# Weights laid out in blocks by the host, modulation gates made as columns, conv rows transposed in the first stage

**Profile.** The page is one execution under the profiler, slowest core; times in us unless marked ns, Lnnn a source line. Parts: engine busy times, 40 slices in busy tenths (PEclk is TensorE's granted clock), DMA queues, the critical chain, the costliest instruction groups (busy, mean ns, idle before and its releaser), DMA issues.

```text
span 5179.8 us, 65831 instructions; the slowest of 8 cores (5131.4 to 5179.8 us)
## 1 busy us (share of the span) xinstructions
PE 4466.4 (86%) x24647; PEld 2248.6 (43%) x24647; DVE 2296.8 (44%) x4581; ACT 1150.6 (22%) x1975; POOL 451.1 (9%) x368
## 2 busy tenths in 40 slices
PE   1128989899898899598882999999999998999998
PEld 1115446456465454243341444444444443444443
DVE  0773232333322324355783455555555555122444
ACT  0001422323323321001564222222222222000000
POOL 2310100100100100001321000000000000000000
PEclk9999999999999999799996999999999999999999
DMA  9542753755836624875667244433333442635653
GB/s 159 171 117 38 94 68 52 87 67 72 90 48 79 85 62 113 141 148 156 223 203 164 57 68 69 70 66 56 65 65 62 68 92 68 248 121 189 232 191 116
DMA packets 633099, 561.98 MB, mean 108 GB/s; under 512 B 232208, under 2 KB 580688, under 8 KB 616144
## 3 DMA queue, kind: packets, MB, share of 16 engines
q0 software_dynamic: 402704, 226.58, 31.2%
q1 hardware_dynamic: 217552, 300.51, 18.8%
q10 hardware_dynamic: 12528, 30.68, 1.7%
HBM read 599.11 MB, written 155.76 MB: 146 GB/s over the span
## 4 chain that ended last, share of the span: by engine, by line
PE 75%; DMA 10%; DVE 7%; issue 4%; POOL 2%; ACT 1%; SPq 1%; DVEq 0%; ACTq 0%; POOLq 0%
PE ps L1793 29%; PE ps L1949 14%; PE ps L692 8%; PE ps L723 5%; PE ps L1437 5%; DMA wad<-w_ada 3%; PE ps L751 3%; PE ps L795 3%; PE ps L671 3%; DMA wbuf<-w_ada 2%; DVE stats L1592 2%; POOL xt L1541 1%; PE ps L1567 1%; DMA gbrow<-b_ada 1%; SPq L1732 1%
## 5 line engine op out<-in xcount | busy, mean ns | idle before, releaser
L1793 PE MATMUL ps<-h2T,wu 128*128 128x512 bf16 x7040 | 1521.3, 379 | 0.0
L1793 PEld LDWEIGHTS ps<-h2T,wu 128*128 128x128 bf16 x7040 | 689.3, 98 | 831.6 <-issue 2.2
L1949 PE MATMUL ps<-wd,zb 128*128 128x512 bf16 x3520 | 763.0, 380 | 18.9 <-DMA zb<-z_d 16.1
L692 PE MATMUL ps<-hT,wbuf 128*128 128x512 bf16 x2560 | 603.8, 391 | 0.0
L1808 ACT ACTIVATE cbuf<-ps,cvT 128x512 f32<-128x512 f32 x440 | 341.2, 775 | 1073.6 <-PE ps L1793 1073.5
L1949 PEld LDWEIGHTS ps<-wd,zb 128*128 128x128 bf16 x3520 | 344.7, 98 | 437.2 <-issue 24.3
L1834 DVE SCALAR_TENSOR_TENSOR cbuf<-ps,cvT,cbuf 128x511 f32<-128x511 f32 x352 | 263.6, 749 | 462.3 <-ACT cbuf L1808 462.3
L692 PEld LDWEIGHTS ps<-hT,wbuf 128*128 128x128 bf16 x2560 | 250.7, 100 | 286.6 <-issue 33.6
L1567 PE MATMUL ps<-wout,mxt 128*128 128x512 bf16 x1280 | 292.4, 391 | 19.0 <-DMA mxt<-mixT_d 18.9
L723 PE MATMUL ps<-hT,wbuf 128*128 128x512 bf16 x1280 | 286.8, 383 | 10.7 <-DVE kT L825 10.7
L1837 DVE SCALAR_TENSOR_TENSOR cbuf<-ps,cvT,cbuf 128x511 f32<-128x511 f32 x352 | 263.8, 749 | 37.7 <-DVE cbuf L1834 1.4
(11 more groups left out here) (225 smaller groups left out, 4088.9 us busy)
## 6 DMA issues: line engine op xcount, KB each, us to landing
zb<-z_d SPq DMA_DIRECT2D x80, 704.0 KB, 7.3
wu<-w_up POOLq DMA_DIRECT2D x44, 1024.0 KB, 9.3
xt<-xs SPq DMA_DIRECT2D x32, 1024.0 KB, 5.8
pt<-posemb SPq DMA_DIRECT2D x32, 1024.0 KB, 8.2
wbuf<-w_in POOLq DMA_DIRECT2D x32, 1024.0 KB, 13.4
wad<-w_ada POOLq DMA_DIRECT2D x64, 512.0 KB, 7.1
z_d<-zs SPq DMA_DIRECT2D x44, 640.0 KB, 3.6
wdb_d<-w_down POOLq DMA_DIRECT2D x44, 512.0 KB, 11.9
```

The source lines that it names most:

```text
L692: mm = pe.matmul(PS[b][:, :], lhsT=wb[:, k, one["jj"] * 128:(one["jj"] + 1) * 128], rhs=hT[:, k, one["tb"] * 512:(one["tb"] + 1) * 512], s ...
L1793: mm = pe.matmul(PS[b][:, :], lhsT=wus[n % NWU][:, k, (j % 2) * 128:(j % 2 + 1) * 128], rhs=h2T[tb][:, k, :], start=(k == 0), stop=(k == K ...
L1949: mm = pe.matmul(PS[bk][:, :], lhsT=zb[u % 2][jp][:, jl, ti * 128:(ti + 1) * 128], rhs=wd[jp][:, jl, qq * 512:(qq + 1) * 512], start=(jg = ...
```

**Timings so far.**

| what | us |
|---|---|
| measured, 3 runs | 5221.56 (median), 5210.45, 5759.35 |
| span of the profiled execution, slowest core | 5179.8 (fastest core 5131.4) |
| TensorE busy | 4466.4 (86%) |
| VectorE busy | 2296.8 (44%) |
| ScalarE busy | 1150.6 (22%) |
| GpSimd busy | 451.1 (9%) |
| queue of GpSimd's DMAs | 402704 packets, 226.58 MB, 31.2% of 16 engines |

**Task.**

```python
mod = jax.nn.silu(cond) @ w_ada + b_ada                    # (.., 6D)
sh1, sc1, g1, sh2, sc2, g2 = split(mod)
h = _layernorm(x) * (1.0 + sc1) + sh1
p = h @ w_in                                               # q k v o gates fr ga gb
hm, C, n, m = _mlstm_bidir(q, k, v, gates + b_gate, C0, n0, m0)
hm = sigmoid(o) * (_layernorm(hm) * w_hnorm)
fr = fft2(fr).real                                         # per channel group
mixed = sigmoid(ga) * (hm @ w_br_m) + sigmoid(gb) * (fr @ w_br_f)
x = _layernorm(ALPHA * x + g1 * (mixed @ w_out), ln1_g, ln1_b)
h = _layernorm(x) * (1.0 + sc2) + sh2
u = h @ w_up
u = up[:, :-2] * w_conv[0] + up[:, 1:-1] * w_conv[1] + up[:, 2:] * w_conv[2] + b_conv
val, gate = split(u)
y = (silu(gate) * val) @ w_down
x = _layernorm(ALPHA * x + g2 * y, ln2_g, ln2_b)
```

**Change tried.** The host stores w_ada, w_in (with the 16 gate columns apart as w_gate), the two branch weights (as one tensor), w_out and w_up so that what one partition receives in one block is contiguous. w_down stays. w_out is loaded in 4 parts in place of 8, a branch block by one DMA in place of two. The blocks of g1 and g2 are computed as columns like the others; after the heads four transposes and one copy turn them to rows, and four DMAs write them to the scratch tensor. The conv rows are loaded and transposed at the start of the first stage.

```diff
@@ first stage @@
+        for tap in range(3):
+            sp.dma_start(out=cvR[:, tap, :], in_=w_conv[tap].rearrange("(j p) -> j p", p=128)).then_inc(*L_cv.up(None, 16))
+        sp.dma_start(out=cvR[:, 3, :], in_=b_conv.rearrange("(j p) -> j p", p=128)).then_inc(*L_cv.up(0, 16))
...
-            g.dma_start(out=wbufs[b][:, 0:KC, 0:256],
-                        in_=w_ada[:, blk * 256:(blk + 1) * 256].rearrange("(p k) n -> p k n", k=KC)).then_inc(
+            g.dma_start(out=wbufs[b][:].rearrange("p k n -> p (k n)").rearrange("p (j m) -> p j m", j=2),
+                        in_=w_ada[2 * blk:2 * blk + 2].rearrange("j p k n -> p j (k n)")).then_inc(*W[b].up(("ada", blk), 16))
...
+        hold.wait_ge(*L_cv.of(0))
+        for tap in range(4):
+            tr = pe.transpose(PS[7][:, tap * 88:(tap + 1) * 88], cvR[:, tap, :], identf[0:88, 0:88])
+        tr.then_inc(*P.up("cvT"))
@@ heads @@
-            if one["ada"] and gm(one["ada"][1]) is not None:
...
-                sp.dma_start(out=gbrow[:], in_=b_ada[sec * D + c0:sec * D + c0 + 128].partition_broadcast(2)).then_inc(
...
-                sp.dma_start(out=g_scr[gm(blk), :, c0:c0 + 128], in_=gstage[:]).then_inc(*L_gs.up(a, 16))
...
+        hold.wait_ge(*V.of("gmrow"))
+        for q in range(4):
+            sp.dma_start(out=g_scr[q // 2, q % 2].rearrange("(k n) -> k n", n=128), in_=gmrow[:, q, :]).then_inc(
...
-        g.dma_start(out=wg[:], in_=w_in[:, 4096:4112].rearrange("(k p) n -> p k n", p=128)).then_inc(*L_wg.up(0, 16))
+        g.dma_start(out=wg[:], in_=w_gate).then_inc(*L_wg.up(0, 16))
...
-            g.dma_start(out=wbufs[jb(m)][:], in_=w_in[:, JOBS[m]:JOBS[m] + 256].rearrange(
-                "(k p) n -> p k n", p=128)).then_inc(*W[jb(m)].up(("job", m), 16))
+            g.dma_start(out=wbufs[jb(m)][:], in_=w_in[JOBS[m]]).then_inc(*W[jb(m)].up(("job", m), 16))
...
-                g.dma_start(out=wad_b[:], in_=w_ada[:, blk * 128:(blk + 1) * 128].rearrange(
-                    "(p k) n -> p k n", k=KC)).then_inc(*L_wad.up(a, 16))
+                g.dma_start(out=wad_b[:], in_=w_ada[blk]).then_inc(*L_wad.up(a, 16))
...
-                    if gm(blk) is not None:
-                        mm = pe.matmul(PS[b][0:2, 0:128], lhsT=condB[:, :, k], rhs=wad_b[:, k, :], start=(k == 0),
-                                       stop=(k == 15))
...
+                    mm = pe.matmul(PS[b][:, 0:2], lhsT=wad_b[:, k, :], rhs=condB[:, :, k], start=(k == 0), stop=(k == 15))
...
+        claim(5)
+        hold.wait_ge(*V.of(("adac", 63)))
+        for q in range(4):
+            tr = pe.transpose(PS[5][0:16, q * 128:(q + 1) * 128],
+                              modT[:, (2, 5)[q // 2] * 16:(2, 5)[q // 2] * 16 + 16, q % 2], identf[:])
@@ branch stage @@
-            for which, w in enumerate((w_br_m, w_br_f)):
-                g.dma_start(out=wbr[r][which][:], in_=w[:, cbk * 128:(cbk + 1) * 128].rearrange(
-                    "(k p) n -> p k n", p=128)).then_inc(*BR[r].up(cbk, 16))
+            g.dma_start(out=wbr[r][:], in_=w_br[cbk]).then_inc(*BR[r].up(cbk, 16))
...
-        for c8 in range(8):
-            g.dma_start(out=wout[:, :, c8 * 256:(c8 + 1) * 256],
-                        in_=w_out[:, c8 * 256:(c8 + 1) * 256].rearrange("(k p) n -> p k n", p=128)).then_inc(
-                            *L_wout.up(c8, 16))
+        for c8 in range(4):
+            g.dma_start(out=wout[:, c8], in_=w_out[c8]).then_inc(*L_wout.up(c8, 16))
@@ up stage @@
-        for tap in range(3):
-            sp.dma_start(out=cvR[:, tap, :], in_=w_conv[tap].rearrange("(j p) -> j p", p=128)).then_inc(*L_cv.up(None, 16))
-        sp.dma_start(out=cvR[:, 3, :], in_=b_conv.rearrange("(j p) -> j p", p=128)).then_inc(*L_cv.up(0, 16))
...
-            g.dma_start(out=wus[q][:], in_=w_up[:, c0:c0 + 256].rearrange("(k p) n -> p k n", p=128)).then_inc(
-                *WU[q].up(n, 16))
+            g.dma_start(out=wus[q][:], in_=w_up[part * 22 + jp2]).then_inc(*WU[q].up(n, 16))
...
-        hold.wait_ge(*L_cv.of(0))
-        for tap in range(4):
-            tr = pe.transpose(PS[7][:, tap * 88:(tap + 1) * 88], cvR[:, tap, :], identf[0:88, 0:88])
```

More of the change, by code:

```diff
@@ L157, in build_program @@
     sm = din("sm", [8])
-    w_ada = din("w_ada", [D, 6 * D])
+    w_ada = din("w_ada", [96, 128, KC, 128])
     b_ada = din("b_ada", [6 * D])
-    w_in = din("w_in", [D, D_IN])
+    w_in = din("w_in", [36, 128, KC, 256])
+    w_gate = din("w_gate", [128, KC, 16])
     b_gate = din("b_gate", [16])
     w_hnorm = din("w_hnorm", [1024])
-    w_br_m = din("w_br_m", [1024, D])
-    w_br_f = din("w_br_f", [1024, D])
-    w_out = din("w_out", [D, D])
+    w_br = din("w_br", [16, 128, 2, 8, 128])
+    w_out = din("w_out", [4, 128, KC, 512])
     ln1_g = din("ln1_g", [D])
     ln1_b = din("ln1_b", [D])
-    w_up = din("w_up", [D, 2 * DFF])
+    w_up = din("w_up", [44, 128, KC, 256])
     w_conv = din("w_conv", [3, 2 * DFF])
@@ L216, in build_program @@
     badaT = A.alloc([128, 96], F32, "badaT")
-    gstage = A.alloc([2, 128], F32, "gstage")
-    gbrow = A.alloc([2, 128], F32, "gbrow")
+    cvT = A.alloc([128, 4, 88], F32, "cvT")
     pers_mark = A.mark()
@@ L231, in build_program @@
     badaR = A.alloc([96, 128], F32, "badaR")
+    cvR = A.alloc([88, 4, 128], F32, "cvR")
     xt = [A.alloc([128, D], F32, "xt") for _ in range(2)]
@@ L236, in build_program @@
     mv1 = [A.alloc([128, 4], F32, "mv") for _ in range(2)]
-    L_cond, L_bada = line("cond_in"), line("bada_in")
+    L_cond, L_bada, L_cv = line("cond_in"), line("bada_in"), line("conv_in")
     X = [line("x%d_in" % b) for b in range(2)]
@@ L263, in pool_first @@
                 hold.wait_ge(*P.of(("ada", blk - NWB)))
-            g.dma_start(out=wbufs[b][:, 0:KC, 0:256],
-                        in_=w_ada[:, blk * 256:(blk + 1) * 256].rearrange("(p k) n -> p k n", k=KC)).then_inc(
-                            *W[b].up(("ada", blk), 16))
+            g.dma_start(out=wbufs[b][:].rearrange("p k n -> p (k n)").rearrange("p (j m) -> p j m", j=2),
+                        in_=w_ada[2 * blk:2 * blk + 2].rearrange("j p k n -> p j (k n)")).then_inc(*W[b].up(("ada", blk), 16))
         for i in range(16):
@@ L287, in dve_first @@
         dve.tensor_copy(out=ident[:], in_=identf[:]).then_inc(*V.up("ident"))
+        hold.wait_ge(*P.of("cvT"))
+        dve.tensor_copy(out=cvT[:].rearrange("p a b -> p (a b)"), in_=PS[7][:, 0:352]).then_inc(*V.up("cvT"))
         hold.wait_ge(*S.of("badaT"))
@@ L334, in pe_first @@
         pe.transpose(PS[1][:, 0:96], badaR[:], identf[0:96, 0:96]).then_inc(*P.up("badaT"))
+        hold.wait_ge(*L_cv.of(0))
+        for tap in range(4):
+            tr = pe.transpose(PS[7][:, tap * 88:(tap + 1) * 88], cvR[:, tap, :], identf[0:88, 0:88])
+        tr.then_inc(*P.up("cvT"))
         hold.wait_ge(*S.of("condB"))
         for blk in range(16):
-            b, wb = blk % 8, wbufs[blk % NWB]
+            b = blk % 8
+            wb = wbufs[blk % NWB][:].rearrange("p k n -> p (k n)").rearrange("p (j k n) -> p j k n", j=2, k=KC)
             if blk == 1:
                 hold.wait_ge(*S.of("badaT"))
+            if blk == 7:
+                hold.wait_ge(*V.of("cvT"))
             if blk >= 8:
@@ L344, in pe_first @@
                 for k in range(16):
-                    mm = pe.matmul(PS[b][:, j * 2:j * 2 + 2], lhsT=wb[:, k, j * 128:(j + 1) * 128],
+                    mm = pe.matmul(PS[b][:, j * 2:j * 2 + 2], lhsT=wb[:, j, k, :],
                                    rhs=condB[:, :, k], start=(k == 0), stop=(k == 15))
@@ L389, in build_program @@
     whn = A.alloc([128, 256], F32, "whn")
+    Cst_at = A.mark()
     Cst = [[A.alloc([128, 2, 257], F32, "Cst") for d in range(2)] for sq in range(2)]
@@ L392, in build_program @@
     Vp = [[A.alloc([128, 257], BF16, "Vp") for d in range(2)] for par in range(2)]
+    gmrow = nc.alloc_sbuf_tensor_at("gmrow_over", [16, 4, 128], F32, offset=Cst_at)
     dnr = [A.alloc([128, 2], F32, "dnr") for d in range(2)]
@@ L420, in build_program @@
     L_wg, L_gc, L_ms, L_om = line("wg_in"), line("gate_consts_in"), line("m_in"), line("m_out")
-    L_wo, L_wad, L_whn, L_gb = line("wo_in"), line("wad_in"), line("whn_in"), line("gate_bias_in")
+    L_wo, L_wad, L_whn = line("wo_in"), line("wad_in"), line("whn_in")
     CS = [line("state%d_in" % d) for d in range(2)]
@@ L429, in build_program @@
     for h in range(NH):
-        JOBS += [h * 256, 1024 + h * 256, 2048 + h * 256] + [5136 + (h * 4 + f) * 256 for f in range(4)]
-    JOBS += [4112 + g * 256 for g in range(4)]
+        JOBS += [h, 4 + h, 8 + h] + [20 + h * 4 + f for f in range(4)]
+    JOBS += [16 + g for g in range(4)]
     def job_end(m):
@@ L497, in build_program @@
         FILL.append(one)
-    def gm(blk):
-        return {2: 0, 5: 1}.get(blk // 16)
     def sp_heads(sp, hold):
@@ L514, in fill @@
                          in_=sgs[r][:]).then_inc(*SG[r].up(gi, 16))
-            if one["ada"] and gm(one["ada"][1]) is not None:
[L516 to L519, removed]
```

(63 more changed lines are left out.)

**Forecast.** Most of the kernel was taken as bound by TensorE, the change acting where it waits for weights. 5221.6 - 35 - 20 - 45 - 20 = 5101.6, rounded to 5103 us for what is added, range 5050 to 5160.

**Outcome.** The kernel now needs 2.6% less time.

Median 5084.9 us against 5217.7 us before: ratio 0.9738, 95% interval 0.9704 to 0.9771, so 2.6% faster, some 133 us. The profiled execution took 5075.8 us, with spans from 5036.9 to 5074.2 us by core.

What follows compares the result with a forecast made beforehand.

Steps and rivals of the forecast that it cites:

- First stage, a quarter off the w_ada blocks: First stage: longer runs take a quarter off the 144 us of the first 16 w_ada blocks, 35 us.
- strongest way to the other side: Weight reads already limited by f32 bytes at 290 GB/s; first stage and w_out give nothing, about 5155 us; within 2% 0.40.
- w_out, a third off the wait: Branch projection: a third off the 57.4 us wait for a block queued behind all of w_out, 20 us.
- Heads, nearly all of the wait for w_ada blocks and the delays from bias and gate rows: Head stages: nearly all the 43.8 us wait for single w_ada blocks goes, with few bias-row and gate-row delays, 45 us.
- Start of the up projection: Up stage: of 72.3 us behind the conv rows only 20 us is won, since TensorE also needs h2T.
- the up projection itself keeps its pace: Up projection: forecast to keep its pace, with no gain or loss counted.
- Transposes and copy after the heads: After the heads: the four added transposes and one copy cost a few us.
- down projection unchanged: Down projection: forecast to keep its pace, with no gain or loss counted.
- The first term: First stage: a quarter off the 144 us of the first 16 w_ada blocks, 35 us.

**Why the prediction was right.**

The forecast of 5103 us and "faster" held: 5084.9 us, inside the range of 5050 to 5160. The main cause of the gain is that TensorE waits less for weights and for what is loaded beside them: in the mean of the eight cores its idle time fell from 681 to 597 us, 84 of the 107 us between the two profiles. The largest share lies in the head stages, which are 51 us shorter. There it takes two parts together, the host's contiguous blocks and the gates made as columns. TensorE's idle time in the heads was 129 us before, 124 with the blocks alone, 140 with the columns alone, and 107 and 101 in two kernels with both. For the whole kernel the mean span of the eight cores is 5187 us before (five executions), 5138 with the blocks alone, 5156 with the columns alone, 5076 with both and 5054 with the conv rows moved as well. So the blocks alone brought 49 us and the columns alone 31, but both together 111, and the blocks are worth 80 once the columns are in. The conv rows' move brought the last 22. Term by term:

- **First stage, a quarter off the w_ada blocks, 35 us: mis-sized, 17 us measured.** I took a lone DMA's figures (half the bytes in as many runs saves only 2.2 of 9.3 us) for the cost in a full stream. In the stream the reads already ran near the limit of their bytes: 6.7 us per 2 MB block before, 6.3 us after, and 3.2 us per block when a run loaded half of each block with as many runs. That is the limit the prediction named as its strongest way to the other side ("limited by their f32 bytes"), and it held for the stream: only some 5 of the 17 us come from the pace of the last twelve blocks. Another 9 came at the start, where the first block was used at 21.5 us instead of 30.5 (means of eight cores). The conv rows, transposed there now, make TensorE wait 15 us of its own, which costs about 1 us, as the blocks stream in meanwhile (last block used at 121.8 us, at 120.9 with the conv rows put back).
- **w_out, a third off the wait, 20 us: 13 us.** The same mis-sizing, with a second reason: while w_out streams, the gate tiles of the other queue come late as well, and TensorE still stands 50 us (57 before).
- **Heads, nearly all of the wait for w_ada blocks and the delays from bias and gate rows, 45 us: 51 us, and the size was nearly right for a reason that the sum did not have.** It added independent savings. The runs showed waits that stand in for each other in the same steps: with the blocks alone the heads took 1418 us, as VectorE then waited 267 us for bias rows (246 before) and TensorE for what VectorE does next; with the columns alone 1409 us, as TensorE then waited 99 us for w_ada blocks (53 before); with both 1361 to 1374 us. Of the 51 us, 16 are shorter matmuls (34.5 + 18.1 us busy in the w_ada blocks before, 36.2 after) and about 30 fewer waits (99 us before, 69 after, waits for w_ada and on state and values, mean of eight cores); the few that are left go with a slightly higher granted clock (0.966 against 0.959 over the heads). Not all of the w_ada wait went: 23 us stayed. And new waits came: ScalarE waits 157 us for its stores where it was 71, and TensorE 29 us for ScalarE's scaled values where it was 5. ScalarE's wait for the stores is longer with either part alone too (128 and 116 us); what makes it so was not settled.
- **Start of the up projection, 20 us of 72 because h2T is needed next: 19 us by the stages.** It starts 31 us sooner and is 12 us longer, for parts of h2T still under way and a clock that rises later. The last part landed 12.7 us after its issue had ended, where the prediction put 10. With the conv rows put back the mean span of the cores is 22 us longer; the times of the slowest core gave 36 us (ratio to before 0.9807 against 0.9738). That the up projection itself keeps its pace, as was forecast, missed by these 12 us.
- **Transposes and copy after the heads, a few us; down projection unchanged: yes.** 779 against 780 us; the four transposes took 0.6 us of TensorE.
- **Sum.** Forecast 118 us; the stages show 107, the times 133. The first profile of the kernel before was a short execution: the mean span of its cores was 5161 us, against 5185 to 5189 in five others. Profiled again, with nothing changed, its heads took 1442 us instead of 1420. TensorE waited there no longer (130 and 129 us) but was busy for 1320 us instead of 1295, at a granted clock of 0.94 instead of 0.96. Measured against this second profile, the heads gained 73 us. Whether the clock made the other four executions longer as well is open, since only the profiled ones show their stages: their mean clock on record is 0.963 in three and 0.959 in one, against 0.964 in the first profile, which would account for a third of the difference in the three and for all of it in the one (an estimate). The total came out near the forecast in part by luck: too much in the first stage and at w_out was made up by the heads, and by executions of the kernel before that were longer than its profile.

The first term could have been bounded from the profile before: from 60 to 120 us the core took in 146 GB/s of bf16, so it read 292 GB/s of float32. The Trainium skill, HBM Reference, Specifications (TRN2), gives about 358 GB/s as the share of a core when its neighbour streams too; by that figure at most 18% of the loading time was left to win, an estimate of 25 us of 136. The stage gained 17 us, so the trace agrees with that bound.

**What to carry to other kernels.**

Before pricing longer runs, work out what a full stream already reads, in the source's type: where it read some 300 GB/s of float32, longer runs made a block 6% faster. On single blocks that an engine waits for they gave more: the heads went from 1409 to 1374 us once the bias rows were gone. Where two loads serve one step of a chain, removing one shows the other; test both together before dropping either. Compare several executions, not one profile of each kernel: one execution here was 26 us short of five others of the same kernel. And a load moved off a queue is worth only the distance to the next thing that is needed: 72 us of waiting gave 19.

**What the runs showed of the hardware.**

- A casting DMA's runs can grow from 1 KB to 8 KB with little gain in a stream: a 2 MB block took 6.3 us instead of 6.7. GpSimd's queue had 402704 packets before and 48720 after for the same bytes, and its share of the engines' time fell only from 31.2% to 24.1%.
- SyncE's issue of a DMA can take long: the five h2T loads of 2 MB took 46 us to issue, one of them 31.22 us; a gate store takes 0.32 us as a rule and took up to 8.3 us on the slowest core.
- A small store can land late behind others. In the heads after the change four gate stores lie within 24 us, but each took some 0.3 us to issue; ScalarE, which may refill the tile only when the store has landed, waited 15.42 us before the third. The store it waited for was issued at 551.4 us, right behind state stores, so it landed some 21 us later (an estimate from the two rows; the later loads of these tiles, of the same 128 KB, land within 3.1 to 3.3 us in the median).

```profile
551.36 23.56 SPq L522 DMA_DIRECT2D sg_d<-sgs  x4
```

```profile
572.72 0.60 ACT L881 ACTIVATE sgs<-ps 128x512 bf16<-128x512 f32 x1 [15.42 <-DMA sg_d<-sgs]
```

- The length of the heads varied between executions of one kernel (1420 and 1442 us), with the granted clock between 0.92 and 0.97 over that stretch on different cores. TensorE's idle time there was the same (129 and 130 us); the projections outside the heads agreed to 1 us.
